# Both halves of gate and up in a row, with the gather of the next rows behind them, in a routed expert loop

### What does this kernel compute?

```python
# one layer, 256 tokens of 2048 elements; 4 groups of 8 experts, each expert 2048 -> 512 -> 2048
x = x + mix @ w_out[l]          # mix: convolution | gated linear attention | forgetting attention
x = x + hier_moe(rmsnorm(x, norm2_g[l]), ...)
return rmsnorm(x, final_norm_g)

def hier_moe(x, wg, bg, we, be, w_gate, w_up, w_down):
    ...                          # top-1 group, top-2 experts inside it: combine (tokens, 4, 8)
    for gi in range(N_GROUPS):
        h = jax.nn.silu(jnp.einsum('td,edf->tef', t, w_gate[gi])) * jnp.einsum('td,edf->tef', t, w_up[gi])
        y = y + jnp.einsum('tef,efd->td', h * combine[:, gi, :, None], w_down[gi])
```

### What does the change do?

In every pass of the loop on TensorE the second half follows the first at once, and the gather of the next rows comes behind it; then gate and up are turned, then the next rows and the weighted selection, then come down and scatter. The work of a block is otherwise the same. The pass now has five If/Else pairs by block width in place of three. Block 0, which stands ahead of the loop, already had both halves in a row; its turns are put in the new order. ScalarE copies gate and up before it copies the gathered rows. VectorE loses one wait, on the count `gu_done`, which the order on TensorE now implies.

```diff
@@ ScalarE's loop
+                with act.If(wide > 0):
+                    read_gate_up(n, WIDE)
+                with act.Else():
+                    read_gate_up(n, NARROW)
                 with act.If(next_wide > 0):
                     read_rows(n + 1, WIDE)
                 with act.Else():
                     read_rows(n + 1, NARROW)
                 with act.If(wide > 0):
-                    read_gate_up(n, WIDE)
                     silu_and_down(n, WIDE)
                 with act.Else():
-                    read_gate_up(n, NARROW)
                     silu_and_down(n, NARROW)
@@ VectorE
             def turned_rows(n, S):
-                if not isinstance(n, int):
-                    dve.wait_ge(gu_done, n)
                 dve.wait_ge(x_turned, n + 1)
@@ TensorE
-            def next_rows(n, S):
-                gather(n + 1, S)
-                turn_rows(n + 1, S)
-                turn_weighted(n)
...
+            def gate_up(n, S, load):
+                first_half(n, S, load)
                 second_half(n, S, load)
-                turn_gate_up(n, S)
-                down_and_scatter(n, S, load)
+
+            def next_turns(n, S):
+                turn_rows(n + 1, S)
+                turn_weighted(n)
...
             with pe.Fori(1, blocks) as n:
...
                 with pe.If(wide > 0):
-                    first_half(n, WIDE, load)
+                    gate_up(n, WIDE, load)
                 with pe.Else():
-                    first_half(n, NARROW, load)
+                    gate_up(n, NARROW, load)
                 with pe.If(next_wide > 0):
-                    next_rows(n, WIDE)
+                    gather(n + 1, WIDE)
                 with pe.Else():
-                    next_rows(n, NARROW)
+                    gather(n + 1, NARROW)
                 with pe.If(wide > 0):
-                    rest_of_block(n, WIDE, load)
+                    turn_gate_up(n, WIDE)
                 with pe.Else():
-                    rest_of_block(n, NARROW, load)
+                    turn_gate_up(n, NARROW)
+                with pe.If(next_wide > 0):
+                    next_turns(n, WIDE)
+                with pe.Else():
+                    next_turns(n, NARROW)
+                with pe.If(wide > 0):
+                    down_and_scatter(n, WIDE, load)
+                with pe.Else():
+                    down_and_scatter(n, NARROW, load)
```

More of the change, by code:

```diff
@@ L1792, in turn_weighted, with begin_first @@
                 ins.then_inc(selw_turned, 1)
-            def next_rows(n, S):
-                gather(n + 1, S)
-                turn_rows(n + 1, S)
-                turn_weighted(n)
-            def first_gate_up(S):
+            def begin_first(S):
                 gather(0, S)
@@ L1807, in first_gate_up @@
                 second_half(0, S, 0)
[L1809 to L1813, removed]
+            def gate_up(n, S, load):
+                first_half(n, S, load)
                 second_half(n, S, load)
-                turn_gate_up(n, S)
-                down_and_scatter(n, S, load)
+            def next_turns(n, S):
+                turn_rows(n + 1, S)
+                turn_weighted(n)
             with pe.If(first_wide > 0):
-                first_gate_up(WIDE)
+                begin_first(WIDE)
             with pe.Else():
-                first_gate_up(NARROW)
+                begin_first(NARROW)
             pe.wait_ge(tables_made, 1)
@@ L1824, in _ @@
             with pe.If(next_wide > 0):
-                next_rows(0, WIDE)
+                gather(1, WIDE)
             with pe.Else():
-                next_rows(0, NARROW)
+                gather(1, NARROW)
             with pe.If(first_wide > 0):
-                rest_of_first(WIDE)
+                turn_gate_up(0, WIDE)
             with pe.Else():
-                rest_of_first(NARROW)
+                turn_gate_up(0, NARROW)
+            with pe.If(next_wide > 0):
+                next_turns(0, WIDE)
+            with pe.Else():
+                next_turns(0, NARROW)
+            with pe.If(first_wide > 0):
+                down_and_scatter(0, WIDE, 0)
+            with pe.Else():
+                down_and_scatter(0, NARROW, 0)
             blocks = pe.value_load(tables[0:1, N_BLOCKS:N_BLOCKS + 1], min_val=3, max_val=MAX_BLOCKS)
```

### Where does the old version spend its time?

How to read it: one execution, slowest core, us unless ns; L and a number is a source line. 1 busy time by engine, 2 the same in 40 slices (tenths; PEclk the granted TensorE clock), 3 DMA queues, 4 the chain that set the end, 5 groups by cost and what they waited for, 6 DMA issues and landing times.

```text
span 1287.5 us, 21429 instructions
## 1 busy us (share of the span) xinstructions
PE 1050.2 (82%) x8152; PEld 611.7 (48%) x8153; DVE 485.4 (38%) x852; ACT 287.8 (22%) x355; POOL 43.1 (3%) x72
## 2 busy tenths in 40 slices
PE   9999999999998777767777887777767778875774
PEld 8999888878875323223323223332223322332331
DVE  5545799875535232222222222322222222233223
ACT  5334355355412111111111111111111111111112
POOL 1202030020000000000000000000000000000000
PEclk9999999999999898888799999989888899999888
DMA  8547533536578999999999998999999999999995
GB/s 327 183 158 201 196 131 133 194 131 222 175 305 343 377 430 429 428 430 429 427 431 428 429 424 363 430 431 428 428 431 427 430 429 428 418 430 430 429 428 223
DMA packets 59503, 448.79 MB, mean 349 GB/s; under 512 B 4111, under 2 KB 4241, under 8 KB 35793
## 3 DMA queue, kind: packets, MB, share of 16 engines
q1 hardware_dynamic: 58464, 446.71, 84.2%
q0 software_dynamic: 720, 0.60, 0.5%
q10 hardware_dynamic: 288, 1.06, 0.2%
HBM read 446.25 MB, written 2.10 MB: 348 GB/s over the span
## 4 chain that ended last, share of the span: by engine, by line
PE 47%; DMA 39%; DVE 6%; issue 3%; ACT 3%; SPq 1%; DVEq 0%; ACTq 0%
DMA wbuf<-in_ffn_w_down 30%; PE bank L1711 10%; PE bank L1753 8%; PE bank L1503 7%; PE bank L1382 6%; DMA arena<-in_ffn_w_up 5%; PE bank L1464 4%; DMA wbuf<-in_ffn_w_up 3%; PE bank L1765 2%; PE bank L1693 2%; PE bank L1436 2%; DVE w_split L899 2%; DMA wbuf<-in_w_in 2%; PE bank L1413 1%; DVE arena L917 1%
## 5 line engine op out<-in xcount | busy, mean ns | idle before, releaser
L1711 PE MATMUL bank<-wbuf,arena 128*32 128x256 f32 (+1 forms) x2656 | 217.9, 451 | 51.8 <-DMA wbuf<-in_ffn_w_up 39.6
L1325 DVE TENSOR_TENSOR y<-bank,y 128x512 f32<-128x512 f32 x240 | 146.2, 680 | 182.0 <-PE bank L1765 182.0
L1257 DVE TENSOR_TENSOR arena<-bank,arena 128x128 f32<-128x128 f32 (+1 forms) x30 | 9.4, 313 | 469.1 <-ACT arena L809 469.1
L1711 PEld LDWEIGHTS bank<-wbuf,arena 128*32 128x32 f32 (+1 forms) x2656 | 101.3, 126 | 162.8 <-issue 76.9
L1753 PE MATMUL bank<-wbuf,arena 128*32 128x512 f32 (+1 forms) x960 | 136.7, 624 | 50.3 <-DMA wbuf<-in_ffn_w_down 28.4
L899 DVE TENSOR_TENSOR w_split<-wbuf,w_split 128x4096 fp32r<-128x4096 f32 x29 | 128.4, 4428 | 77.8 <-ACT w_split L658 77.8
L658 ACT ACTIVATE w_split<-wbuf 128x4096 fp32r<-128x4096 f32 x29 | 105.2, 3627 | 146.5 <-DMA wbuf<-in_w_in 118.8
L1711 PE MATMUL bank<-hT,arena 128*32 128x256 f32 (+1 forms) x432 | 91.8, 543 | 46.2 <-DMA arena<-in_ffn_w_up 33.2
L1765 PE MATMUL bank<-arena 32*128 32x512 f32 (+1 forms) x480 | 95.3, 631 | 26.6 <-ACT arena L814 26.6
L798 ACT ACTIVATE arena<-bank 128x512 f32<-128x512 f32 x36 | 20.9, 596 | 389.9 <-PE bank L1693 389.9
L1753 PEld LDWEIGHTS bank<-wbuf,arena 128*32 128x32 f32 (+1 forms) x960 | 33.6, 117 | 129.6 <-issue 58.1
(11 more groups left out here) (344 smaller groups left out, 1007.6 us busy)
## 6 DMA issues: line engine op xcount, KB each, us to landing
wbuf<-in_ffn_w_down SPq DMA_DIRECT2D x60, 2048.0 KB, 22.2
wbuf<-in_ffn_w_gate SPq DMA_DIRECT2D x45, 2048.0 KB, 18.8
wbuf<-in_ffn_w_up SPq DMA_DIRECT2D x45, 2048.0 KB, 23.3
wbuf<-in_w_in SPq DMA_DIRECT2D x21, 2048.0 KB, 7.5
hT<-in_ffn_w_gate SPq DMA_DIRECT2D x15, 2048.0 KB, 27.0
arena<-in_ffn_w_up SPq DMA_DIRECT2D x15, 2048.0 KB, 31.4
wbuf<-in_w_out SPq DMA_DIRECT2D x8, 2048.0 KB, 8.0
y<-in_x SPq DMA_DIRECT2D x4, 1024.0 KB, 8.7
```

The lines of the kernel that those rows point to most:

```text
L1325: V.tensor_tensor(cols, bank[SCATTER_BANK[s]][:, :], cols, ALU.add).then_inc(y_added, 1)
L1711: ins = mm(bank[4][S * j:S * (j + 1), 0:width], xTe[:, kk * S:(kk + 1) * S], weights[j // (J // 2)][:, a:a + width], start=(kk == 0), stop ...
```

### How long did it take before?

| what | value |
|---|---|
| time, median of three | 1289.83 us |
| profiled execution: its time / its span | 1289.26 us / 1287.5 us |
| TensorE busy (PE) | 1050.2 us, 82% of the span |
| VectorE / ScalarE busy | 485.4 us / 287.8 us |
| DMA | 448.79 MB, mean 349 GB/s |
| chain that ended last | PE 47%, DMA 39%, DVE 6% |
| largest entry of that chain | DMA wbuf<-in_ffn_w_down, 30% |

### Did it help?

Run time went down by 0.55%.

| | before | after |
|---|---|---|
| time, median of twelve | 1290.3 us (1286.89 to 1296.31) | 1283.59 us (1281.43 to 1286.65) |
| ratio | | 0.9945, 95% interval 0.9931 to 0.9958 |
| span of the profiled execution | 1287.5 us | 1281.8 us |
| TensorE busy | 1050.2 us | 1057.7 us |
| mean granted clock | 0.937 | 0.921 |

A forecast was written before the change was run, and what follows sets the result against it. The prediction took the DMA stream as the bound, with gains only where it runs dry: 3.9 + 4.9 + 0.9 = 9.7 us off 1289.8 us. It expected 1280.5 us, range 1277 to 1287 us.

The forecast's parts named there:

- lull at 412 us: Dry stretch of the DMA stream, 3.5 us lost; block 0 already has its halves in a row, so it stays.
- The bound: In the expert loop the DMA stream, about 430 GB/s, sets the time; some 17 us of other loads lie ahead.
- the lull at 772 us: Dry stretch at a wide block, 3.7 us plus dips of about 1.2 us; buffer freed 5 us sooner, 4.9 us won.
- the one near 1100 us: The slice of the profile at 418 GB/s, which may give 0.9 us.
- The first lull: Dry stretch at 444 to 452 us; block 1's second half ends about 5 us sooner, so 3.9 us are won.
- The end: The end of the kernel hangs on the last down load and is as before.
- The way to a slower kernel: Two added branches cost 1.8 us each, down starts later in wide blocks, the 772 us lull grows: 1292 us.

The follow-up runs named there:

- light loads: The kernels before and after the change, each load inside the loop fetching a quarter of its bytes: 1199.26 us in the old order, 1134.95 us in the new.

### Why was the prediction right in its direction and bound, and where it missed?

The main cause: the DMA stream of weights bounds the loop at about 430 GB/s, and the change can only win where that stream ran dry. Beside a first lull at 412 us, which stayed, it ran dry for 10.0 us in three places before the change and for 2.3 us after it; 6.0 of the 7.7 us won lie in the passes over wide blocks, where TensorE's pass became 2.5 us shorter (34.04 to 31.50 us), so that it no longer fell behind the stream. About 1.5 us were given back at the end of the kernel. The kernel went from 1290.3 to 1283.59 us (ratio 0.9945, interval 0.9931 to 0.9958).

- **The bound was right.** The prediction held that moving TensorE's work inside an ordinary block changes nothing, since some 17 us of loads wait in the queue. The waits agree: 52 us of TensorE's waits on ScalarE and VectorE vanished, and the waits for weights grew by 41 us. With loads of a quarter of the bytes the same reordering took 1199.26 us to 1134.95 us, 64.3 us. The full loads hide all but a tenth of that. The Trainium skill, "HBM Reference", section "Specifications (TRN2)", gives about 425 GB/s for a core that streams alone, bounded by its 16 DMA engines; this trace shows 428 to 431 GB/s in the full slices, in agreement.
- **The lulls were found, and the wide blocks' gains had the right size.** 4.9 us were forecast for the lull at 772 us and 0.9 us for the one near 1100 us; 5.1 and 0.9 us were won. The lull at 412 us stayed, as forecast.
- **But their cause was misjudged.** The prediction gave the larger share (3.5 of some 5.5 us) to the gather and turns that no longer stand ahead of the second half, so that its buffer is asked for sooner. With that request delayed by some 4 us and all else as changed, the wide blocks' lulls stayed away (0.2 us in all). With both halves in a row but the turns in their old sequence, 3.8 us of lulls remained in the wide blocks: the wide pass was 32.97 us, and the stream then waited for down's buffer, which comes next in the order of the requests. With the gather left between the halves and only the turns interleaved, the pass was 32.42 us, these lulls were gone and the kernel had the ratio of the full change, 0.9945. So what ends these lulls is the shorter pass, in which turns of one kind cover ScalarE's and VectorE's work on the other; with it the request for down comes sooner too, 24.8 us into the pass and not 27.3 us. That 32.42 us should be short enough and 32.97 us not rests on one profile each.
- **The first lull was oversized.** The step that failed: the second half of block 1 "ends about 5 us sooner, before the stream is dry: 3.9 us won". It ended 2.6 us sooner (its buffer was asked for at 445.5 us, not 448.1 us), and 3.8 us of lull became 2.1 us: 1.7 us won. The 5 us are the stretch from 439.18 to 444.18 us, and 1.59 us of it was no work but a still of TensorE, which did not go away: in the changed kernel it stood still for 1.61 and 2.66 us in the middle of the products of block 1, the loop's first pass. Here the early request is what counts: with it delayed, the lull was 4.1 us. The trace shows what goes on beside these stills. The queue of instructions (the page's `q8 instruction`) fetched 16384 bytes from 434.93 to 435.96 us and again from 441.11 to 442.18 us, and the stills ended 1.3 and 1.4 us behind, at 437.27 and 443.59 us; after 455 us, with the loop's first pass over, it fetched nothing more. With light loads two such fetches began 0.3 and 5.0 us into the pass and not 3.6 and 9.8 us, and there was no still. So the stills belong to the first fetch of the loop's code while the DMA is full; that the fetch is what holds TensorE up is read from these times, and no run changes it alone. The Trainium skill, "Runtime: NRT & Kernel Launch", section "Instruction fetch mechanics", says that an engine's instructions are refilled in blocks of 16 KiB over a DMA queue of its own; the size agrees with this trace.
- **The end was not "as before".** That step failed too. The last load landed 7.2 us sooner, but the span ended only 5.7 us sooner: from its landing to the end it was 20.1 us, not 18.6 us. The gather and turns now stand between the last second half and down, and the last second half ran for 4 us at a granted clock of 0.50 (1.2 GHz, where 1.00 is 2.4 GHz) and took 6.16 us, after TensorE had waited 3.86 us for its weights. With small products in that wait it took 3.59 us, and from the landing to the end it was 18.9 us. The Trainium skill, "TensorE: Matmul & The Clock Gate", section "HAM oscillation — how this bites in real kernels", describes this: a wait for data between bursts drops TensorE to its slow clock, and the next burst starts slow. This trace agrees. With the gather left between the halves it was 18.6 us, as before the change.
- **The way to a slower kernel did not come.** Two added branches were to cost up to 1.8 us each in wide blocks. The wide pass became 2.5 us shorter with them.

The prediction's sum was 9.7 us off 1289.8 us, which is 1280.1 us (it says 1280.5 us); 6.7 us came. Of the 3.0 us missing, the first lull accounts for 2.2 us and the end for 1.5 us, less the 0.2 us by which the wide blocks gave more than forecast. Together that is 3.5 us; the 0.5 us between the two has no cause here and is less than the interval's 1.7 us on either side. The differences between the experiments (1284.6 to 1287.6 us, intervals of some 2 us on either side) are near their noise; the division of the cause rests on the windows of their traces, one profile each.

### What carries over to other kernels?

When a stream of loads bounds a loop, price a reordering of the compute engine only at the places where the stream runs dry, and look for every buffer whose release the next request waits for, not only the one that the change frees sooner. A shorter pass helps all of them; an earlier release of one can merely move the wait to the next. Then price the end by itself: work moved behind the last wait for data is paid in full there, and a longer single wait can cost the clock of what follows it.

### What was not expected of the hardware?

- TensorE's stills in the first pass through the loop (1.61 and 2.66 us after the change) were absent when the loop's loads were a quarter as large, while the still of 2.8 us at the loop's head stayed. The fetches of instructions beside the stills took 1.0 to 1.1 us each with full loads and 0.9 to 1.0 us with light ones, but began 3.3 and 4.8 us later in the pass.
- With light loads TensorE's clock fell after the pause of 2.3 to 2.8 us without products at the head of a pass, and not after each: in the old order in 19 of 24 narrow passes, in the new order in 13 of 24. Some of the other passes ran at the full clock behind a pause as long. What decides this was not settled. It is not the main part of the 64.3 us, where 53 us were expected: TensorE's busy time differs by 8.6 us, its waits on ScalarE and VectorE by 51.9 us.
